# Norm blocks multiplied row block by row block, half of two blocks' remainders subtracted by GpSimd

### What is the reference?

```python
def rms_norm(x, w):
    xf = x.astype(jnp.float32)
    y = xf * lax.rsqrt(jnp.mean(xf * xf, axis=-1, keepdims=True) + NORM_EPS)
    return (y * w.astype(jnp.float32)).astype(x.dtype)

def modulate(x, norm_w, shift, scale):
    return rms_norm(x, norm_w) * (1.0 + scale) + shift

def layer(x, cond, l, rope, ctx_kv):
    sh_a, sc_a, g_a, sh_f, sc_f, g_f = adaln_params(cond, mod_w[l], mod_b[l])
    o, k, v = token_mixer(modulate(x, norm_attn[l], sh_a, sc_a), l, rope, ctx_kv)
    x = x + g_a * o
    f = conv_ffn(modulate(x, norm_ffn[l], sh_f, sc_f), w_up[l], conv_w[l], conv_b[l], w_down[l])
    return x + g_f * f, k, v
```

### What does the change do?

TensorE now waits for one row block at a time and multiplies it at once with the units of that token block. Of the token blocks n = 1 and n = 2, the remainders of odd k are made by GpSimd, as one subtraction over 384 tokens; since GpSimd adds no shift there, ScalarE adds the shift a second time, in place in `full`, before it signals. In the feed-forward norms the order of TensorE's work changes too: `spread` of the second block stands behind row block 3 of the first unit, and that unit starts only when both its own bank and that of the other unit are free.

```diff
+def normed_banks(g, pe, norm, n, units, after=None):
+    for k in range(KC):
+        norm.ready(pe, n, k)
+        done = [product(pe, g.PS[:, bank, 0:NB], g.wh[:, j, k, :], g.wl[:, j, k, :], g.Hh[:, k, n * NB:(n + 1) * NB],
+                        g.Hl[:, k, n * NB:(n + 1) * NB], k == 0, k == KC - 1) for j, bank in units]
+        if after and k == after[0]:
+            after[1]()
+    return done
...
+    def on_pool(self, n, k):
+        return n > 0 and k % 2 == 1
...
+    def wait_low(self, eng, n, k):
+        dve, pool = self.lows(n, k)
+        if self.on_pool(n, k):
+            eng.wait_ge(self.b.lo_p, pool)
+        else:
+            eng.wait_ge(self.b.lo_d, dve)
...
         for lo, hi, cond in token_parts(n):
-            last = act.activation(self.g.Hh[:, k, lo:hi], self.full[:, k % 2, lo - n * NB:hi - n * NB], ACT.Identity,
-                                  bias=self.g.mod[:, self.shift + k, cond:cond + 1])
+            src, shift = self.full[:, k % 2, lo - n * NB:hi - n * NB], self.g.mod[:, self.shift + k, cond:cond + 1]
+            last = act.activation(self.g.Hh[:, k, lo:hi], src, ACT.Identity, bias=shift)
+            if self.on_pool(n, k):
+                last = act.activation(src, src, ACT.Identity, bias=shift)
         last.then_inc(self.b.hi_d, 1)
...
         if n * KC + k >= 2:
-            dve.wait_ge(self.b.lo_d, c - 1)
+            self.wait_low(dve, *((n, k - 2) if k >= 2 else (n - 1, k + KC - 2)))
...
+    def low_on_pool(self, pool):
+        for n in range(NN):
+            for k in range(KC):
+                if self.on_pool(n, k):
+                    pool.wait_ge(self.b.hi_d, self.k0 + n * KC + k + 1)
+                    pool.tensor_tensor(self.g.Hl[:, k, n * NB:(n + 1) * NB], self.full[:, k % 2, :],
+                                       self.g.Hh[:, k, n * NB:(n + 1) * NB].bitcast(F32), ALU.subtract).then_inc(self.b.lo_p, 1)
+
+    def ready(self, pe, n, k):
+        pe.wait_ge(self.b.hi_d, self.k0 + KC * n + k + 1)
+        self.wait_low(pe, n, k)
... input phase
             nf.root(pool, 2)
+            nf.low_on_pool(pool)
...
+            pe.wait_ge(b.w_lo, 2)
             for n in range(2):
...
+                done = normed_banks(g, pe, nf, n, list(enumerate(AHEAD_BANKS[n])))
+            done[-1].then_inc(b.up_mm, 1)
... trunk
             nf.root(pool, 2)
+            nf.low_on_pool(pool)
...
                 nx.root(pool, NN - 1)
+                nx.low_on_pool(pool)
...
-                if (m, n) in ((KC - 1, 1), (KC - 1, 2)):
-                    nf.spread(pe, n - 1)
+                if (m, n) == (KC - 1, 1):
+                    nf.spread(pe, 0)
...
             def first_ups():
+                def banks_free(n):
                     for j in range(2):
                         pe.wait_ge(b.added, 18 + WO_BANK.index(3 * j + n) + 1)
...
+                pe.wait_ge(b.w_lo, KC - 2 + 1)
+                banks_free(0)
+                normed_banks(g, pe, nf, 0, [(0, 0)], (3, lambda: nf.spread(pe, 1)))
+                nf.mean(pe, 2)
+                pe.wait_ge(b.w_lo, KC - 2 + 2)
+                linear_bank(g, pe, 3, g.wh[:, 1], g.wl[:, 1], 0)
+                nf.spread(pe, 2)
+                for n in (1, 2):
+                    banks_free(n)
+                    done = normed_banks(g, pe, nf, n, [(0, n), (1, 3 + n)])
+                for last in done:
+                    last.then_inc(b.up_mm, 1)
...
+            pe.wait_ge(b.w_lo, KC - 2 + 4 * GROUPS + 1)
+            normed_banks(g, pe, nx, 0, [(0, 3)])
             nx.mean(pe, NN - 1)
+            pe.wait_ge(b.w_lo, KC - 2 + 4 * GROUPS + 2)
+            linear_bank(g, pe, 5, g.wh[:, 1], g.wl[:, 1], 0)
             nx.spread(pe, NN - 1)
...
+            pe.wait_ge(b.dn_add, DN * GROUPS)
+            normed_banks(g, pe, nx, 1, [(0, 4), (1, 7)])[-1].then_inc(b.up_mm, 1)
```

More of the change, by code:

```diff
@@ L342, in __init__, with lows @@
         self.q0, self.a0, self.k0, self.n0 = 24 * index, 21 * index, 24 * index, NN * index
+        self.d0, self.p0 = 16 * index, KC * index
+    def on_pool(self, n, k):
+        return n > 0 and k % 2 == 1
+    def lows(self, n, k):
+        before = [(i, j) for i in range(NN) for j in range(KC) if (i, j) <= (n, k)]
+        pool = sum(self.on_pool(*x) for x in before)
+        return self.d0 + len(before) - pool, self.p0 + pool
+    def wait_low(self, eng, n, k):
[4 more added lines that the diff above has]
+            eng.wait_ge(self.b.lo_d, dve)
     def square(self, act, e):
@@ L420, in low @@
         c = self.k0 + n * KC + k
+        if self.on_pool(n, k):
+            return
         dve.wait_ge(self.b.xr_d, c + 1)
@@ L427, in low @@
         last.then_inc(self.b.lo_d, 1)
-    def ready(self, pe, n):
-        pe.wait_ge(self.b.hi_d, self.k0 + KC * (n + 1))
-        pe.wait_ge(self.b.lo_d, self.k0 + KC * (n + 1))
+    def low_on_pool(self, pool):
+        for n in range(NN):
+            for k in range(KC):
+                if self.on_pool(n, k):
+                    pool.wait_ge(self.b.hi_d, self.k0 + n * KC + k + 1)
[4 more added lines that the diff above has]
+        self.wait_low(pe, n, k)
 HEAD_UNITS = [HEADS, 0]
@@ L477, in phase_input @@
         "zeroed rows_in lam_in x_in0 x_in1 x_in2 mw0 mw1 mw2 mw3 w_in0 w_in1 const par_t par_e silu x_t x_e x_sq mw_used mod_row"
-        " mod_t mod_e coef lam_steps lam_exp w_hi w_lo ms_d r_d bc xr_d hi_d lo_d up_mm saved", reused=True)
+        " mod_t mod_e coef lam_steps lam_exp w_hi w_lo ms_d r_d bc xr_d hi_d lo_d lo_p up_mm saved", reused=True)
     xin = [b.x_in0, b.x_in1, b.x_in2]
@@ L682, in phase_trunk @@
         "x_in0 x_in1 pads w_in0 w_in1 d_in w_hi w_lo d_hi d_lo wo_mm added up_mm up_out conv silu prod a_hi a_lo dn_mm dn_add"
-        " sq_d acc_d stat ms_d r_d bc xr_d hi_d lo_d saved end_mm end_out end_conv end_prod end_hi end_lo")
+        " sq_d acc_d stat ms_d r_d bc xr_d hi_d lo_d lo_p saved end_mm end_out end_conv end_prod end_hi end_lo")
     w_in, x_in = [b.w_in0, b.w_in1], [b.x_in0, b.x_in1]
@@ L953, in first_ups @@
             def first_ups():
-                for n in range(NN):
-                    nf.ready(pe, n)
+                def banks_free(n):
                     for j in range(2):
-                        if n == 0:
-                            pe.wait_ge(b.w_lo, KC - 2 + j + 1)
                         pe.wait_ge(b.added, 18 + WO_BANK.index(3 * j + n) + 1)
[L960 to L964, removed]
+                pe.wait_ge(b.w_lo, KC - 2 + 1)
[10 more added lines that the diff above has]
+                    last.then_inc(b.up_mm, 1)
             def down_bank(x, m, n):
```

### Where does the old version spend its time?

One profiled execution on the slowest core, in us unless ns is written; L12 is line 12 of the kernel. 1 busy time (PEld: TensorE's weight loads), 2 busy tenths in 40 slices (PEclk: granted clock), 3 DMA queues, 4 the chain that ended last, 5 costly groups with the idle time before them and its releaser, 6 DMA issues. The chain is left out here.

```text
span 3488.3 us, 51766 instructions
## 1 busy us (share of the span) xinstructions
PE 3287.2 (94%) x20797; PEld 3044.4 (87%) x20797; DVE 1875.5 (54%) x2696; ACT 1186.9 (34%) x2113; POOL 951.9 (27%) x730
## 2 busy tenths in 40 slices
PE   5999999997989999999988999998899999999997
PEld 4888888886989999999988877776798999999997
DVE  5565566664265555555465566665336555455455
ACT  3344444444231212122133566555423212122122
POOL 1122222222432222322242122222142222322221
PEclk8999999999999999999999999999999999999999
DMA  6333333333211111111113111001321111111101
GB/s 243 99 105 98 107 116 112 113 84 113 91 63 40 42 36 36 42 54 42 36 43 84 29 31 42 24 24 52 125 66 60 43 37 36 42 54 42 36 30 61
DMA packets 206660, 229.79 MB, mean 66 GB/s; under 512 B 30564, under 2 KB 173533, under 8 KB 205341
## 3 DMA queue, kind: packets, MB, share of 16 engines
q1 hardware_dynamic: 186973, 162.69, 15.4%
q10 hardware_dynamic: 11664, 42.47, 3.7%
q0 software_dynamic: 7856, 22.29, 1.8%
HBM read 181.79 MB, written 31.98 MB: 61 GB/s over the span
## 5 line engine op out<-in xcount | busy, mean ns | idle before, releaser
L192 PE MATMUL psum<-Hh,wh 128*128 128x384 f32 x3360 | 1142.1, 340 | 38.0 <-ACT Hh L400 16.3
L194 PE MATMUL psum<-Hl,wh 128*128 128x384 f32 x3360 | 1130.1, 336 | 0.0
L193 PE MATMUL psum<-Hh,wl 128*128 128x384 f32 x3360 | 1129.9, 336 | 0.0
L299 DVE SCALAR_TENSOR_TENSOR x<-psum,mod,x 128x384 f32<-128x384 f32 (+2 forms) x768 | 376.9, 514 | 645.9 <-PE psum L194 610.4
L192 PEld LDWEIGHTS psum<-Hh,wh 128*128 128x128 f32 x3360 | 636.2, 189 | 45.6 <-issue 23.4
L193 PEld LDWEIGHTS psum<-Hh,wl 128*128 128x128 f32 x3360 | 635.8, 189 | 0.0
L194 PEld LDWEIGHTS psum<-Hl,wh 128*128 128x128 f32 x3360 | 635.1, 189 | 0.0
L874 POOL TENSOR_TENSOR wl<-wr,wh 128x1024 fp32r<-128x1024 f32 x88 | 219.6, 2495 | 988.8 <-ACT wh L764 988.8
L824 ACT ACTIVATE ff_u<-psum 128x768 f32<-128x768 f32 x86 | 70.0, 814 | 1092.4 <-PE psum L194 1092.4
L1036 DVE SCALAR_TENSOR_TENSOR ff_c<-ff_u,par,ff_c 128x1153 f32<-128x1153 f32 x172 | 371.6, 2161 | 15.6 <-DVE ff_c L1033 5.4
L192 PE MATMUL psum<-ff_ah,ff_dh 128*128 128x384 f32 x1056 | 365.0, 346 | 13.3 <-DVE x L299 8.5
(11 more groups left out here) (229 smaller groups left out, 4244.2 us busy)
## 6 DMA issues: line engine op xcount, KB each, us to landing
wr<-w_up SPq DMA_DIRECT2D x88, 512.0 KB, 3.9
ff_dr<-w_down SPq DMA_DIRECT2D x22, 1024.0 KB, 6.0
da_mw<-mod_w ACTq DMA_DIRECT2D x40, 512.0 KB, 3.9
wr<-mod_w ACTq DMA_DIRECT2D x40, 512.0 KB, 4.9
wr<-w_qkv_diff SPq DMA_DIRECT2D x24, 512.0 KB, 18.4
x<-x_save SPq DMA_DIRECT2D x16, 576.0 KB, 6.4
in_mw<-mod_w SPq DMA_DIRECT2D x8, 1024.0 KB, 11.1
Hh<-oh_save SPq DMA_DIRECT2D x14, 576.0 KB, 10.2
```

What stands on the lines that cost most here:

```text
L192: pe.matmul(out, w_hi, m_hi, start=start, stop=False)
L193: pe.matmul(out, w_lo, m_hi, start=False, stop=False)
L194: return pe.matmul(out, w_hi, m_lo, start=False, stop=stop)
L299: last = dve.scalar_tensor_tensor(g.x[:, m, lo:hi], g.PS[:, bank, lo - n * NB:hi - n * NB], g.mod[:, gate + m, cond:cond + 1], g.x[:, m, l ...
```

### How long did it take before?

| | us |
|---|---|
| profiled execution, time / span | 3490.11 / 3488.3 |
| TensorE busy (share of span) | 3287.2 (94%) |
| VectorE / ScalarE / GpSimd busy | 1875.5 / 1186.9 / 951.9 |
| input norm: VectorE from first `scale` to last `low` | 47.23 to 79.34 |
| input phase: TensorE idle until it starts the first token block | 9.0 |
| first TensorE work behind the input phase's barrier | 80.32 |
| first feed-forward norm: `spread` of block 2, start | 962.40 |
| same: last gated add of the output projection (`add_out(23)`), start | 964.75 |
| same: TensorE starts token blocks 1, 2, 3 | 964.94, 978.00, 989.97 |
| same: GpSimd `root` of block 3, start | 970.19 |
| same: ScalarE begins to read unit 0 (`up_mm`), GpSimd begins the next unit's remainder (3.56 long) | 995.98, 998.26 |
| norm at the first layer's end: VectorE last `low` ends, first TensorE work behind the barrier | 1856.13, 1856.57 |
| second feed-forward norm: TensorE idle ahead of its three blocks | 1.60, 3.14, 3.41 |

### What happened to the run time?

The edit hardly moved the run time (+0.38%).

The changed kernel takes 3505.55 us (median of seven runs, 3503.8 to 3509.65) against 3492.69 us for the kernel before on the same chips (seven runs, 3489.4 to 3495.56). The ratio is 1.0038 with a 95% interval of 1.0028 to 1.0048: slower by 12.9 us. The profiled execution has a span of 3503.0 us, 14.7 us more than before.

The account below looks back on a forecast made before the run. TensorE was taken to bound the kernel (94% busy), waiting at the norms for the VectorE and ScalarE chain. Terms 4 + 5 + 2 x 2, less a little for clock, gave +12 us, 3503 us, range 3491 to 3511.

Parts of the forecast that it names:

- the buffers' round: Second and third token blocks: odd buffer's scale, two ScalarE passes, GpSimd subtraction take 3.0 and 3.45 us, before 2.36 and 2.87.
- at the two barriers only the chain's speed counts: Input phase and first layer's end: VectorE ends last, so the slower chain adds about +4 and +5 us.
- The +4 in the input phase: Input barrier: slower pairs, four per token block, +2.5 and +2.3 us per norm, forecast as about +4 us.
- GpSimd's root of the third token block: First layer's end: this root also stands ahead of GpSimd's subtractions, part of the about +5 us there.
- the early start: Feed-forward norms: TensorE finishes about 1 us after the last row block, but delays eat this up; +1 to +3 us each.
- the late spread: Feed-forward norms: second block's spread moves from 962.4 to about 968.5 us; third block's root shifts 1 to 2 us.
- a warmer clock: Whole kernel: a warmer TensorE clock takes a little off the sum; no separate size given.
- The other side: Norms: GpSimd keeps pace with 2.36 us a pair, waits (16.3 + 9.0) vanish almost whole, 3466 us; over 0.2% faster: 0.12.
- The sum: Whole kernel: 4 + 5 + 2 x 2, less a little for a warmer TensorE clock, gives +12 us, 3503 us.

### Why was the prediction right?

Lengths below are, where nothing else is said, those from a norm's first scaling on VectorE to the first work behind the barrier, or in the feed-forward norms to the first convolution, each in one profiled execution.

**That the buffers' round would be slower than before: right, and it is the main cause.** It was argued that VectorE's two scalings and subtractions of a pair of row blocks (2.36 us, 2.87 in the third token block) would be replaced by a round of scale, two ScalarE passes and a GpSimd subtraction of 3.0 and 3.45 us. Measured were 2.88 and 3.37 us. The change took 0.61 us of work from VectorE in each pair and put 0.60 + 1.00 us on two other engines, one behind the other, in the loop through the same two buffers. With the remainders put back on VectorE, and TensorE still multiplying row by row, the kernel took 3491.8 us instead of 3505.6; the four norms together shrank from 175.5 to 158.2 us.

**That at the two barriers only the chain's speed counts: right, but the sum behind it was off.** Forecast were about +4 us in the input phase and +5 at the first layer's end; measured +4.03 and +4.14. TensorE finishes early there and idles 13.8 and 8.7 us until the barrier opens, so multiplying early brings nothing. With every remainder on VectorE, and TensorE still row by row, the two lengths were 33.11 and 38.38 us against 33.09 and 38.60 before.

The +4 in the input phase was met in part by luck. The sum had four slower pairs in each of two token blocks, 2.5 + 2.3 = 4.8 us, and was then written as about 4 without a reason. In the trace only five rounds run at the full length, two in the second token block and three in the third (2 x 0.52 + 3 x 0.50 = 2.5 us); up to the last scaling the chain is 2.3 us later. Two terms that were in no sum made up for it. The last remainder ends 3.33 us behind its scaling where it was 2.42, +0.9. And TensorE's first work behind the barrier starts 1.78 us behind GpSimd's last remainder, where it was 0.98 us behind VectorE's, +0.8.

At the first layer's end GpSimd's root of the third token block does stand ahead of its first subtraction, as forecast: VectorE waits 1.42 us for that one where it waits 0.35 in the input phase. From the second token block's first scaling to the last scaling the chain takes 23.03 us there, before 19.44, +3.6, and the last remainder adds 0.9; this barrier opens no later behind it than before (0.36 us, before 0.45), and the first token block's part is 0.3 us shorter. That gives the +4.14 for which +5 was forecast.

**That the early start would be eaten up in the feed-forward norms: right.** Forecast were +1 to +3 us each; measured +2.26 and +2.85. Two forces stand against each other. Multiplying row by row shortens the tail: with the remainders on VectorE the first convolution follows the last remainder by 2.45 us, where it was 7.4 us before. But the chain ahead of it ends later, by the longer round (the feed-forward lengths fall by 4.2 and 4.7 us when the remainders go back to VectorE) and by the late spread (they fall by 3.2 and 3.8 us when only TensorE's old order is put back). The last row block was forecast ready near 996 us and the first unit to end near 997 to 999, in the time of the old trace. Taken back by the 6.97 us by which the norm starts later in the changed trace, they came at 997.3 and 998.7.

**The late spread: right in kind, too small in size.** This is the step in which TensorE spreads the second token block's factors, without which VectorE cannot scale it. It was to stand behind the last gated add and four row blocks, at about 968.5 us in the time of the old trace, and to shift GpSimd's root for the third block by 1 to 2 us. The wait for the gated add is there, 4.74 us, as this timeline of TensorE in the changed kernel shows:

```profile
972.67 0.58 PE L192 MATMUL psum<-Hh,wh 128*128 128x384 f32 x1 [4.74 <-DVE x L311]
...
976.40 0.83 PE L424 MATMUL psum<-ident,ff_r 128*128 128x128 f32 x6
979.18 0.72 PE L406 MATMUL psum<-ones_d,ff_c 128*128 128x1 f32 x6
```

The forecast 968.5 is 975.5 in this trace; the spread began at 976.4. The root began at 980.18, which is 973.2 in the old time, 3.0 us later than the 970.19 before in place of 1 to 2. More than half of these 3.0 us is a term that the sum did not have, the granted clock. These are the windows of the changed kernel (stretch, its length, busy us and instructions of TensorE, its weight loads, VectorE, ScalarE and GpSimd, granted clock, DMA share, GB/s):

```profile
972.70:976.40 3.70, 3.70 (x13) 3.70 (x14) 0.00 (x0) 1.26 (x2) 3.31 (x2) 0.54 0.00 0
976.00:980.00 4.00, 4.00 (x28) 4.00 (x27) 1.82 (x4) 1.65 (x3) 0.43 (x1) 0.98 0.58 178
990.00:1005.00 15.00, 12.59 (x64) 10.53 (x63) 7.81 (x22) 8.87 (x24) 4.72 (x5) 1.00 0.00 1
```

After the idle 4.74 us the granted clock was 0.54 over the four row blocks ahead of the spread, the lower of the two levels (1.2 GHz) nearly throughout, and the twelve matmuls took 3.7 us where at the full clock they are 0.17 us apart, 2.1 us: 1.6 us lost. In the kernel before, TensorE had two shorter idles there, 1.45 and 1.60 us, with the spread between them, and the clock stayed at 1.00. The Trainium skill, "TensorE: Matmul & The Clock Gate", Part 1, says that the engine's default state is throttled and that activity releases it; the trace agrees: the clock was back at 0.98 in the next 4 us of full work.

**That a warmer clock would give a little back: wrong.** The mean granted clock of the profiled execution fell from 0.981 to 0.976, and TensorE was busy 3294.6 us with the same 20797 matmuls, before 3287.2. In the third token block the clock was better: 1.00 while TensorE took each row block as it came, against 0.72 in the first 6 us behind the whole-block wait of before, as this window of the kernel before shows:

```profile
989.90:996.00 6.10, 6.03 (x26) 6.06 (x27) 0.00 (x0) 0.02 (x1) 0.00 (x0) 0.72 0.01 3
```

The longer idles cost clock instead: the one at the gated add, and the 8.7 us at the first layer's end, where the clock was 0.56 over the next 5.6 us and had been 1.00 behind an idle of 0.3 us. How much of this reaches the kernel's time is not shown.

**The other side, GpSimd keeping pace and all waits falling away (3466 us), did not come.** It fails at both ends. Without the second pass of ScalarE the pairs take 2.40 and 2.68 us, about what VectorE alone needs, and the kernel took 3492.3 us, as before. And with the remainders on VectorE, where TensorE had 16.3 us less to wait for whole blocks, the feed-forward norms gained only 1.8 to 1.9 us each: the wait moved to the gated add (4.7 us in each) and to the weights of the next unit. Before, that unit's rounding and remainder ran while TensorE multiplied the second unit of the third block; now both units end together, and TensorE waits 5.4 us for the weights in place of 1.8.

**The sum.** Forecast +12 us to 3503 us; measured +12.9 us, 3505.55 us, with the lengths of the four norms at +13.3 us. The main cause of the measured outcome is the loop through the double buffer that ScalarE's second pass and GpSimd's subtraction made longer, 2.88 and 3.37 us a pair against 2.36 and 2.87. Taking it out is worth 13.8 us in the medians (3505.55 to 3491.77). TensorE's new order in the feed-forward norms is the smaller cost: putting the old one back took the medians from 3505.55 to 3502.3 us, with overlapping intervals, and the two norms down by 3.2 and 3.8 us in the traces. The sum came close because its cause was right, and in part because an overcount of pairs and left-out terms met.

### What carries over to other kernels?

Work handed from the busiest engine to an idle one helps only if the loop through the shared buffers gets no longer. With two buffers, add up everything that happens to one buffer until it may be written again, signals included, and compare that with the work of the pair on the busiest engine: here 2.88 against 2.36 us, and the idle engine's 1 us counted in full. Count how many rounds really run at that length, and add what comes behind the last one. Ask also what ends the stage: at a barrier set by the chain, an earlier consumer gains nothing. And where a consumer is fed piece by piece, see whether the ends of its units still hide the preparation of the next one.

### What did the runs show of the hardware that was not expected?

GpSimd's subtraction over 128x384 took 1.00 us, and VectorE's, with the shift added in the same instruction, 0.61 us, a ratio of 1.6. The Trainium skill, "GPSIMD Engine Reference", section 3.1, has GpSimd 1.96 times slower for an addition of 2048 elements; the trace agrees in direction, with a smaller ratio at 384 elements and with another instruction on VectorE.

A VectorE subtraction with both large operands in SBUF, 0.61 us elsewhere, stretched to 2.79 us when a GpSimd subtraction of 2.41 us ran, and to 2.80 us at the same place before the change. VectorE, then GpSimd, in the first feed-forward norm after:

```profile
964.53 2.79 DVE L461 SCALAR_TENSOR_TENSOR Hl<-ff_c,mod,Hh 128x384 fp32r<-128x384 f32 x1
```

```profile
964.50 2.41 POOL L919 TENSOR_TENSOR wl<-wr,wh 128x1024 fp32r<-128x1024 f32 x1 [3.96 <-ACT wh L809]
```

The Trainium skill, "GPSIMD Engine Reference", section 1, lists the SBUF interfaces as shared with VectorE, with contention for VectorE instructions of two SBUF inputs; these rows agree. The new GpSimd subtractions met no such instruction: they fell into the 1.1 us in which VectorE waited for them, and took 0.99 to 1.02 us each. So these rows show no such contention in the loss.

The input phase's barrier opened later behind GpSimd than behind VectorE. In the four kernels where a GpSimd subtraction came last, TensorE's first work behind the barrier began 1.77 to 1.78 us after its end; in the two where VectorE's came last, 0.98 and 0.99 us. At the first layer's end the same comparison gives 0.36 to 0.37 and 0.32 to 0.45 us, so it is not a property of every barrier; the reason is not shown.
